# A hybrid RG-LRU and sparse-attention block on eight cores: small columns joined to x, transposing matmuls, quartered gate products, the first convolution tap on ScalarE, filler matmuls dropped

**Trace summary.** The page is one execution under the profiler, slowest core; times in us unless marked ns, Lnnn a source line. Parts: engine busy times, 40 slices in busy tenths (PEclk is TensorE's granted clock), DMA queues, the critical chain, the costliest instruction groups (busy, mean ns, idle before and its releaser), DMA issues.

```text
span 159.8 us, 2539 instructions; the slowest of 8 cores (156.7 to 159.8 us)
## 1 busy us (share of the span) xinstructions
PE 140.4 (88%) x964; PEld 105.9 (66%) x964; DVE 123.7 (77%) x279; ACT 69.8 (44%) x117; POOL 5.7 (4%) x20
## 2 busy tenths in 40 slices
PE   3509799999999998999999999999978799999970
PEld 2009668766677686998796646897655587796420
DVE  1048899999999999999997899755792977893241
ACT  3078033555233880000005489566979323456300
POOL 3000000000002005200000000000000000000000
PEclk9999999999999999999999999999999995699998
DMA  5999999999999279989998000099999993200002
GB/s 153 167 275 336 334 339 343 329 345 326 318 338 325 86 250 258 291 281 364 324 322 349 2 4 0 0 330 254 306 314 328 340 361 137 66 6 0 0 0 66
DMA packets 7311, 35.83 MB, mean 224 GB/s; under 512 B 1922, under 2 KB 2178, under 8 KB 3972
## 3 DMA queue, kind: packets, MB, share of 16 engines
q1 hardware_dynamic: 7074, 35.49, 69.2%
q10 hardware_dynamic: 226, 0.19, 0.4%
HBM read 35.42 MB, written 0.26 MB: 223 GB/s over the span
## 4 chain that ended last, share of the span: by engine, by line
PE 48%; DVE 22%; DMA 11%; issue 8%; ACT 8%; ACTq 0%; SPq 0%; DVEq 0%
DMA raw<-gate_w 7%; DVE raw L607 6%; DMA cols_sb<-cols 5%; PE ps L1161 5%; PE ps L989 4%; PE ps L1035 4%; PE ps L1186 4%; PE ps L1062 4%; PE ps L944 4%; PE ps L999 4%; PE ps L990 4%; DVE a_lo L622 4%; DVE xn L615 3%; PE ps L977 3%; DVE h_hl L627 3%
## 5 line engine op out<-in xcount | busy, mean ns | idle before, releaser
L958 PE MATMUL ps<-h_hl,a_hi 128*128 128x512 f32 x96 | 30.3, 397 | 1.8 <-DVE h_hl L627 1.8
L958 PEld LDWEIGHTS ps<-h_hl,a_hi 128*128 128x128 f32 x96 | 17.7, 190 | 7.2 <-DVE a_lo L622 3.7
L607 DVE CUSTOM_DVE_ANT_0 raw<-raw,c_b,cols_sb 128x1024 f32<-128x1024 f32 x16 | 19.9, 1280 | 0.2 <-DMA raw<-ada 0.2
L958 PE MATMUL ps<-h_hl,a_lo 128*128 128x512 f32 x48 | 18.7, 390 | 0.0
L989 PE MATMUL ps<-hi,h_hl 128*128 128x256 f32 x64 | 16.6, 299 | 0.7 <-DVE lru_x L653 0.7
L990 PE MATMUL ps<-hi,h_hl 128*128 128x256 f32 x64 | 15.6, 283 | 0.0
L989 PEld LDWEIGHTS ps<-hi,h_hl 128*128 128x128 f32 x64 | 12.2, 191 | 1.9 <-issue 1.9
L990 PEld LDWEIGHTS ps<-hi,h_hl 128*128 128x128 f32 x64 | 12.2, 191 | 0.5 <-issue 0.5
L405 ACT ACTIVATE h_hl<-xn,mod 128x512 fp32r<-128x512 f32 x8 | 5.8, 726 | 15.1 <-DVE xn L615 15.1
L944 PE MATMUL ps<-ones,sq_sum 128*128 128x1 f32 x32 | 7.0, 353 | 5.7 <-DVE sq_sum L596 5.7
L663 DVE SCALAR_TENSOR_TENSOR lru_h<-lru_x,cols_sb,lru_h 128x512 f32<-128x512 f32 x16 | 11.8, 746 | 0.0
(11 more groups left out here) (207 smaller groups left out, 249.9 us busy)
## 6 DMA issues: line engine op xcount, KB each, us to landing
raw<-w_p SPq DMA_DIRECT2D x12, 1024.0 KB, 15.3
raw<-ada SPq DMA_DIRECT2D x8, 1024.0 KB, 14.9
w<-w SPq DMA_DIRECT2D x2, 2048.0 KB, 15.8
raw<-gate_w SPq DMA_DIRECT2D x4, 1024.0 KB, 13.6
a_raw<-w_a SPq DMA_DIRECT2D x8, 384.0 KB, 15.9
xn<-x_t SPq DMA_DIRECT2D x4, 512.0 KB, 8.1
bd<-w_rg SPq DMA_DIRECT2D x4, 64.0 KB, 9.4
x_res<-x_own SPq DMA_DIRECT2D x1, 256.0 KB, 2.6
```

Of the source, the lines that this page charges most:

```text
L607: v.tensor_tensor_reduce(out=r[:, part], in0=r[:, part], in1=c_b[:], scale=0.5, scalar=b_col[:, part, k:k + 1], op0=ALU.mult, op1=ALU.add, ...
L958: last = mm(dst, w[k % A_HL][:, cols], a[:, k, :], start=(k == 0 and n == 0), stop=(k == KC - 1 and n == 2))
```

**Old kernel.**

| | us |
|---|---|
| median of 3 runs (lowest, highest) | 161.99 (161.11, 163.03) |
| the profiled execution | 161.59 |
| its span, slowest core | 159.8 |
| spans of the eight cores | 156.7 to 159.8 |
| TensorE busy | 140.4 (88%) |
| VectorE busy | 123.7 (77%) |
| ScalarE busy | 69.8 (44%) |

**Task.**

```
mod = silu(c) @ w_ada + b_ada;  shift, scale, gate = split(mod, 3)
h = rms_norm(x) * (1 + scale) + shift
x_lru, z_lru, q, k_cmp, v_cmp, k_slc, v_slc, k_win, v_win, gate_logits, z_nsa = split(h @ w_in)
xc = causal_conv(x_lru, 4 taps) + conv_b
r = sigmoid(xc @ w_a + b_a);  i = sigmoid(xc @ w_x + b_x)     (8 blocks of 64 channels)
a = exp(-8 * r * softplus(-lambda));  h_lru = scan(a, sqrt(1 - a^2) * i * xc)
y_lru = rms_norm(h_lru) * silu(z_lru)
kc, vc = gelu MLP over blocks of 32 tokens of k_cmp, v_cmp;  q, kc, k_slc, k_win rms-normed
o = g0 * attention(q, kc, vc) + g1 * selected(q, k_slc, v_slc) + g2 * window(q, k_win, v_win)
y_nsa = rms_norm(o) * silu(z_nsa)
out = x + gate * (concat(y_lru, y_nsa) @ w_out)
```

**Change tried.**

- `cols` is no longer a tensor of its own: its 109 columns (padded to 112, `HEAD`) stand ahead of x in `x_t`, and the first piece of x brings them.
- ScalarE squares the first piece of x ahead of `c_b`, and takes exp for softplus and the first root there. VectorE does the small column steps and the softplus in the head. `rs_diag` is gone: four products spread `root` over the partitions by a stride of zero. The eight filler products are gone.
- Phase A: `modulate(k)` stands right ahead of `normalise(k)`. `ada` and `w_a` pieces alternate in the queue.
- x_lru is copied by ScalarE without a mask; the edge between the sequence's end and its beginning is zeroed in three columns of each block boundary (`edge`) and in the scan's factor. The convolution's last tap with the bias is one ScalarE step; three taps are left on VectorE. The `cmp_stack(1)` stands behind `conv(0)`.
- `gates_of`: each of the two products becomes two of 64 x 64, and the results of the second lie on swapped halves, which ScalarE reads in two steps. The gates stand between key products; query product half 0 moves ahead of the key products.
- One rsqrt for keys and queries together. `factor(u)` scales the 512 probabilities, and every turn is a transposing matmul with `ident`. The second half of `gate_acc(1)`, and those of `gate_acc(2)`, move one place later.

Cut to its core:

```diff
-ITEMS = [("ada", k) for k in range(KC)] + [("w", 0), ("w", 3), ("w", 1), ("w", 2), ...
+ITEMS = [("ada", k) for k in range(KC)] + [("w", 0), ("w", 1), ("w", 3), ("w", 2), ...
...
-        for n in range(4):
-            sp.dma_start(xn[:, 2 * n:2 * n + 2, :], x_t[:, 2 * n:2 * n + 2, :]).then_inc(x_in[n], 16)
+        sp.dma_start(xc[:, 0:HEAD + 2 * S], x_t[:, 0:HEAD + 2 * S]).then_inc(x_in[0], 16)
...
-        act.dma_start(cols[:], cols_dram).then_inc(cols_in, 16)
-        act.wait_ge(cols_in, 16)
+        act.wait_ge(x_in[0], 16)
...
+        act.wait_ge(xlru_done, 1)
+        for ct in range(CT):
+            sc.activation(lru_x[:, ct, 3:S + 3], bank(B_X[ct]), ACT.Copy).then_inc(lru_x_ready, 1)
+        act.wait_ge(edge_zero, 1)
+        for ct in range(CT):
+            sc.activation(lru_h[:, ct, :], lru_x[:, ct, 3:S + 3], ACT.Identity, scale=cols_a[:, ct, R_CW + 3:R_CW + 4],
+                          bias=cols_a[:, ct, R_CB:R_CB + 1]).then_inc(conv_first, 1)
...
-                act.wait_ge(rg_mm, 2 * ct + m + 1)
-                sc.activation((lru_c, lru_d)[m][:, ct, :], bank(B_RG[m]), ACT.Tanh, ...
+            sc.activation(lru_c[:, ct, :], bank(B_RG[0]), ACT.Tanh, ...
+            for e in range(2):
+                sc.activation(lru_d[rows, ct, :], ps[other, B_RG[1], :], ACT.Tanh, ...
...
+        square_sum(1)
+        square_sum(2)
+        for n in range(6):
+            softplus(n)
+        square_sum(3)
+        for n in range(6, 16):
+            softplus(n)
...
-        link(v.reciprocal(root[:], root[:]))
-        v.tensor_tensor(rs_diag[:], ...
+        v.reciprocal(root[:], root[:]).then_inc(rs_ready, 1)
+        modulate(0, (0,))
         for k in range(KC):
-            if k + 1 < KC:
-                modulate(k + 1)
+            if k:
+                modulate(k)
...
-            v.tensor_scalar(diag[u % 2][:], ident[:], fac[:, u:u + 1], gates[:, 1 + u % 2, u // 2:u // 2 + 1], ALU.mult,
-                            ALU.mult).then_inc(diag_done, 1)
+            v.tensor_scalar(sc_sb[u % 3][:], sc_sb[u % 3][:], fac[:, u:u + 1], gates[:, 1 + u % 2, u // 2:u // 2 + 1], ALU.mult,
+                            ALU.mult).then_inc(p_scaled, 1)
...
-        mm(bank(B_RS), ones[:], rs_diag[:].rearrange("p t n -> p (t n)"), start=True, stop=True).then_inc(rs_mm, 1)
+        for t in range(T):
+            last = mm(bank(B_RS)[:, t * P:(t + 1) * P], root[:, t:t + 1].broadcast_to([P, P]), ident[:], start=True, stop=True)
...
-        for _ in range(WARM):
-            mm(bank(B_X[0])[:, 0:P], ones[:], blocks[:], start=True, stop=True)
...
-            for m in range(2):
-                mm(bank(B_RG[m]), bd[:, m, ct, :], lru_h[:, ct, :], start=True, stop=True).then_inc(rg_mm, 1)
+            for e in range(2):
+                rows, other = slice(e * HD, e * HD + HD), slice(HD - e * HD, P - e * HD)
+                gate_a = mm(ps[rows, B_RG[0], :], bd[rows, 0, ct, :], lru_h[rows, ct, :], start=True, stop=True)
+                gate_x = mm(ps[other, B_RG[1], :], bd[rows, 1, ct, :], lru_h[rows, ct, :], start=True, stop=True)
...
-                last = mm(bank(B_PT[u % 2])[:, kt * P:(kt + 1) * P], sc_sb[u % 3][:, kt * P:(kt + 1) * P], diag[u % 2][:], start=True, stop=True)
+                last = turned(bank(B_PT[u % 2])[:, kt * P:(kt + 1) * P], sc_sb[u % 3][:, kt * P:(kt + 1) * P], ident[:])
```

More of the change, by code:

```diff
@@ L152, in build_program @@
     cols_a = cols[:, K_A:K_Q].rearrange("p (c r) -> p c r", r=ROWS)
-    keep = small("keep", [P, S])
+    late, edge = small("late", [P, S]), small("edge", [P, S // HD - 1])
     valid, own_slot = small("valid", [P, 1]), small("own_slot", [P, 1])
-    diag = [sb(f"diag{n}", [P, P], r_ksq[0] + 512 * n) for n in range(2)]
     y = sb("y", [P, 2 * CT, OWN], r_y + 2048)
@@ L388, in act_program @@
             sc.activation(sq[n % 2][:], xn[:, 2 * n:2 * n + 2, :], ACT.Square).then_inc(x_sq, 1)
+        square(0)
+        act.wait_ge(c_mm, 1)
+        sc.activation(c_b[:].rearrange("p (b n) -> p b n", b=2), ps[:, B_C[0]:B_C[0] + 2, :], ACT.Tanh, scale=0.5).then_inc(c_tanh, 1)
+        act.wait_ge(lam_ready, 1)
+        sc.activation(lam_e[:], lam_abs[:], ACT.Exp, scale=-1.0).then_inc(lam_exp, 1)
+        act.wait_ge(eps_ready, 1)
+        sc.activation(root[:, 0:1], eps[:], ACT.Sqrt).then_inc(rs_root, 1)
+        for n in range(1, 4):
+            square(n)
         def a_high(k):
@@ new lines, in dve_program @@
+        for k in range(KC):
+            if k:
+                modulate(k)
+            else:
+                dve.wait_ge(rs_mm, 1)
+            normalise(k)
+            a_low(k)
+            h_low(k)
+        h_wait(dve, KC - 1)
+        dve.wait_ge(h_hi_ready, KC)
+        v.tensor_tensor(h_own[:], h_hi[:, :, S0:S].bitcast(F32), h_lo[:, :, S0:S].bitcast(F32), ALU.add).then_inc(own_ready, 1)
+        for p in PKV:
+            v.tensor_tensor(**low(dve, p)).then_inc(lo_done, 1)
+        link(v.memset(lru_x[:, :, 0:3], 0.0))
@@ L1068, in queries_turned @@
             pe.wait_ge(qn_ready, 1)
-            for kv in range(KV):
-                for a in range(2):
-                    last = mm(ps[kv * HD:kv * HD + HD, B_QT, 256 + a * P:256 + (a + 1) * P], qn[:, 2 * kv + a, :], ident[:], start=True, stop=True)
+            for a in range(2):
+                last = turned(bank(B_QT)[:, 256 + a * P:256 + (a + 1) * P], qn[:, a].rearrange("p k d -> p (k d)"), ident[:])
             last.then_inc(qt_mm, 1)
-        for t in range(T):
+        gates_of(0)
+        pe.wait_ge(hi_done, 2)
+        for t in range(3):
+            kv_high(t, 1, 0)
+        gates_of(1)
+        kv_high(3, 1, 0)
+        for t in range(3):
+            kv_low(t, 1, 0)
+        gates_of(2)
+        kv_low(3, 1, 0)
+        kv_high(0, 1, 1)
+        kv_low(0, 1, 1)
+        kv_high(1, 1, 1)
+        gates_of(3)
+        kv_low(1, 1, 1)
+        hidden()
+        queries_turned()
+        keys_turned()
+        for t in range(2, T):
             kv_high(t, 1, 1)
             kv_low(t, 1, 1)
-            if t == 0:
-                gates_of(1)
-            if t == 1:
-                gates_of(2)
-                gates_of(3)
-                hidden()
-                queries_turned()
-                keys_turned()
         def hidden_turned():
```

327 lines of the change are left out of this document (155 added, 172 removed).

**Predicted.** Bounds: late small columns (head), VectorE (phase A), TensorE (middle), VectorE and ScalarE, then TensorE (attention). Gains 2.0 + 3.3 + 0.7 + 1.4 less 1.0 give 6.4: 161.6 becomes 155.2, plus 0.4 for the median 155.6; range 151.8 to 160.3.

**Effect.** Run time went down by 3.7%.

The changed kernel takes 156.2 us (median of 4 runs, 155.6 to 157.2) against 162.1 for the kernel before in the same rounds: ratio 0.963, 95% interval [0.958, 0.969]. Run again later beside other kernels, it gave 0.956 [0.951, 0.961]. The forecast was 155.6 with a range of 151.8 to 160.3. Some executions, of the kernel before too, run several per cent slower with a lower granted clock; the times, ratios and clocks here leave them out.

What follows compares the result with a forecast made beforehand.

Steps and rivals of the forecast that it cites:

- Head: Start to first normalise step: small columns arrive with x's first piece, so xn(0) starts at 20.15 us instead of 22.50.
- Phase A: Phase after the head: VectorE's period 4.80 us, one TensorE block left behind the last h_low, end 60.1, gain 1.4.
- The slow start: First TensorE block of phase A at the lower clock without fillers: cost taken as 0, between 0 and 4.1 us.
- To the gates: Phase A's end to the gates: half the queries run early, key products at 61.9; 2.0 us gained so far, phase A included.
- Gates: LRU gates: four 64 x 64 quarters run together, 0.9 us per channel tile instead of 1.72; 3.3 us gained over four.
- pairs only: Rival at the LRU gates: only two quarters run together, 1.7 us a tile, no gain there, total 158.9; chance 0.18.
- Hidden layer to scores: Hidden layer's end to first scores: transposing matmuls shorten the wait by 0.7 us (0 to 1.2), first scores at 100.7.
- the middle's gain is given back: Rival before the scores: VectorE's input, key and query steps end the wait, losing 3 of 6 us, total 158.6; chance 0.12.
- Attention: First scores to output products: VectorE ends last, factor(7) ends 35.4 us behind, output products start 39.3 instead of 40.7; 1.4 gained.
- the +0.2: Attention's factor(u) step, scaling 512 columns instead of 128: 0.2 us longer each, eight times; bounds +0.1 to +0.35.
- The clock: Attention: 1.0 us set against the gain for TensorE time at the lower clock level that VectorE does not hide.
- the clock low into the output products: Rival in the tail: TensorE's 11 us behind factor(7) double at the lower clock level, total 166.6; chance 0.05.

**Why the forecast held, and where its steps were off.**

The 156.2 lies 0.6 above the forecast, and several steps missed by more, partly against one another; that the sum came out so near is in part luck, as the adding up below shows. Behind each step: predicted, then measured on core 3.

**Head**: xn(0) at 20.15, then 20.42. The sum was right to 0.3, though the first piece landed later than taken (squares at 6.33, not 5.5) and the last one ended ScalarE's wait at 13.27, not 12.6. As predicted, the softplus, one half of modulate(0), the reciprocal and the spread follow one another without a wait until xn(0). The columns on a transfer of their own cost the gain back, so they carry it all. They carry more: with them apart, phase A ends later than in the kernel before (means over the cores 62.67 and 61.00), since in that kernel modulate(1) was done before xn(0), and the softplus was not yet in the way.

**Phase A**: period 4.80, then 4.81 (h_low(0) to h_low(7) 33.69). Its end 60.1, then 60.87: the last h_low ended at 56.40 instead of 56.0, the first pass comes 0.15 behind it, and the block takes 4.32 with its last pass, not 4.1. So phase A ends 0.6 earlier than before (61.49), not 1.4, and on the mean of the cores 0.7 (61.00, then 60.33). The reason given for the gain, one block left instead of two, is not what gained it: the run with the older order has two blocks left and, less its wait for `ada`, is as fast to 0.1 on the slowest core. The slow start cost nothing, as taken: with the fillers it was over 4 us sooner and the end did not move.

**To the gates**: key products at 61.9, then 62.87, 0.8 of it from the end of phase A and 0.2 from the query half (2.0 for 1.75 from block to key products). From there to the gates 14.5, then 14.49. I had not seen that the new order lets ScalarE wait 2.42 for a weight piece; that is the 0.2.

**Gates**: 3.3, then 2.2 by the run with whole products (2.5 against the 15.95 that the kernel before took from the start of the second key half to the hidden layer; now 13.46). This term was mis-sized by a third. That four quarters run together was right, and the likeliest rival, pairs only, is out: in the changed kernel the passes of both row halves start within 0.02 us of each other into the same two banks, each bank's halves on different partitions. The Trainium skill (TensorEngine Tiling (Array Packing), Restrictions and Gotchas) says that different row tiles can't work into one PSUM bank at once; this case's trace doesn't agree, and the measurement decides. What I left out is the change of form: between ordinary products 0.12 is the pace, but the first quarter comes 0.21 behind the product ahead of it, the key product behind the quarters 0.52 after the last of them, where the two rounds of quarters are 0.46 apart, and the next 0.22 later. The run with whole products has none of this: its 1.96 is four passes of 0.43 and two steps of 0.12.

**Hidden layer to scores**: 11.7 (12.42 of before, 94.31 to 106.73, less 0.7), then 11.34, so 1.1 gained. First scores 100.7, then 102.16: 1.4 late, 1.0 from ahead of the gates and 0.8 from them, less 0.4 here. The 11.34 is the same in the run with whole gates, so the rival in which the middle's gain is given back did not come.

**Attention**: factor(7) ended 34.3 behind the first scores, where I had 35.4; the wider factor step took 0.55, as the +0.2 said (0.35 of before), and VectorE no longer waits for gate weights. Which term of the sum was 1.1 too long is not worked out. Behind it, core 0 needs 3.7, near my 3.9. So on core 0, which has little of the lower level, the stage takes 38.1 where I had 39.3 (and before 40.7).

**The clock**: 1.0 set against it; between first scores and output products core 3 lost 2.8 to core 0, and records under 0.96 lost 1.4 on the mean. The sign and the place were right, the price on the slowest core was not, and this is the largest miss: the kernel's time is that of its slowest core, and in nine of the ten executions at least one core has a record under 0.96. The rival with the clock low into the output products didn't come: they ran at 1.00. Its milder form did: the change lowered the mean clock from 0.984 to 0.967. The Trainium skill (TensorE: Matmul & The Clock Gate, Part 4) says that transposing matmuls don't count as busy in the same way as others for the clock. Plain turns at the same places raised it to 0.984, the kernel before's, which agrees, but they also give TensorE twice the passes, so the runs don't separate kind from amount. In time it made no gain.

Added up on the profiled core: the first scores 1.4 late, the attention's own work 1.2 early, the clock 1.8 more than set (2.8 less 1.0), together 2.0. That core, the slowest of the slowest execution, has a span of 155.4 where the sum had 153.4 (155.2 less 1.8). The forecast then put the median 0.4 above the profiled execution; here it lies 1.0 below (156.2 and 157.2). So 1.4 of the 2.0 cancelled by which execution was profiled, and that is luck.

**Not tried**: the conv tap back on VectorE, the gate_acc order alone, and the change without the transposing matmuls outside the turns; that they cost and gain what the sum said is only argued from the absence of their waits.

**What to carry to other kernels.**

Put small inputs that everything waits for into the first large transfer: it was worth some 2.3 us of 162 here (2.7 on the slowest core), the surest part of the change. When an engine's work is shortened, ask what the shorter work does to its clock on the slowest of the cores, and price that from rows at both levels; filling the gaps is no free cure: fillers that fitted their gap left the clock as it was, and longer ones, which raised it, pushed back the work behind them and gained no time that these runs show. Take a filler's length from its row before sizing it. When a step is moved and a kernel with the older order is slower, look for a wait that the move itself brought before crediting the order. An idle time before an instruction (here 2.42 us) costs only as much as somebody then waits for what it releases (here 0.2).

**What was not expected of the hardware.**

- Mixing forms on TensorE had a price of its own here: eight 64 x 64 passes of 512 columns take 0.93 for two rounds of four (0.46 apart), but from the ordinary product ahead of them to the second one behind them it is 1.45, of which only 0.24 are two ordinary steps: 0.28 are left, and between full passes there are none.
- One program on equal work had 3.4 to 17.1 us at the lower level on its eight cores in a single execution (clocks 0.988 to 0.943), all begun between 117.9 and 125.7 us, in or behind the same part-idle stretch.
- Two fillers (2.0 us) in a gap of 2.1 us left the clock as it was (0.965), four (3.7 us) raised it to 0.981.
- TensorE ran at half the later pace for the first 5 us of phase A (22.9 to 28.1) while the profile gave its granted clock as 1.00.
- The ratio of one unchanged kernel to the kernel before moved from 0.963 to 0.956 between two sets of runs, so less than 1% can be told only side by side.
